# Two fused transformer layers: constants loaded one by one, fillers moved, last weight units taken row tile by row tile

### Which function is being tuned?

```
u = rms_norm(h, g_mix_pre);  qa, ka, va, qh, fh, ih, gh = split(u @ w_in)
ya = swa_with_sinks(qa, ka, va, sinks)         # 8 heads of 64, window of 128 rows
yh = hgrn2(qh, fh, ih, gh, lb, onorm_g)        # 4 heads of 128, chunks of 64 rows
h = h + rms_norm(concat(ya, yh) @ w_out, g_mix_post)
u = rms_norm(h, g_x_pre);  m = rms_norm(mem, g_mem)
h = h + rms_norm(cross_attention(u, m, wq, wk, wv, wo), g_x_post)   # 4 heads of 256
u = rms_norm(h, g_ffn_pre)
h = h + rms_norm((silu(u @ w_gate) * (u @ w_up)) @ w_down, g_ffn_post)
```

### Which lines change?

- The six loads of the second layer's constants, issued together on ScalarE's queue, are issued in four places between the panels wk1 and the attention, with a semaphore of their own for five of them.
- In the sliding-window attention one filler instead of two runs ahead of the rounds, so that each later filler comes one round later; in rounds 0, 1 and 8 it runs ahead of the turn of the probabilities. The rounds at which ScalarE and VectorE copy the results stay.
- The first two units of wv1 move from behind wout2 to before and behind the first turn of o2; the first unit of wo1 moves ahead of the last two of wo0.
- In wout2_1, wo1 and dn1 the last two units are multiplied for tile 0, then for tile 1. The norm behind them is done for each tile by itself (its own power on GpSimd), both halves of tile 0 before those of tile 1, and the transposes and stores follow in that order.
- In HGRN2's output the four matmuls of one kind come before those of the other.

```diff
+EARLIER = {"wout2_0": (("wv1", 0), ("wv1", 1)),
+           "wo0": (("wo0", 0), ("wo0", 1), ("wo1", 0))}
-LEAD = {"mla": 0, "swa": 2, "x": 0}
+LEAD = {"mla": 0, "swa": 1, "x": 0}
+WORK_FIRST = {"mla": (), "swa": (0, 1, 8), "x": ()}
-SWA_DENSE = (0, 1, 2, 3, 4, 5, 8, 10, 12, 14)
+SWA_DENSE = (0, 1, 2, 3, 4, 5, 6, 9, 11, 13, 15)
+BY_ROW_TILE = ("wout2_1", "wo1", "dn1")
...
             def panel(name, outs, step, before=None):
+                tail = units_of[name][-2:] if name in BY_ROW_TILE else []
                 for u in units_of[name]:
+                    if tail and u == tail[0]:
+                        continue
+                    if tail and u == tail[1]:
+                        for v in tail:
+                            pe.wait_ge(unit_ready, v + 1)
+                        for use in outs:
+                            for v in tail:
+                                hi, lo = halves_of_unit(v, nk)
+                                for kk in range(nk):
+                                    ins = step(units[v][1] + kk, use, hi[:, kk, :], lo[:, kk, :], False,
+                                               v == u and kk == nk - 1)
+                                if v == u:
+                                    fill(ins, use)
+                                elif use == outs[-1]:
+                                    ins.then_inc(w_used, 1)
+                        yield
+                        continue
...
+                if name in UNSCALED:
+                    ps_ = list(pairs or range(kt // 2))
+                    for p in ps_:
+                        claim(("turn", name, p), banks[p % 2] if banks else next_small())
+                    for t in range(T):
+                        for p in ps_:
+                            pe.wait_ge(res_ready, RES[BEFORE[name]] - 2 * T + 2 * t + p // 2 + 1)
...
+                    if n in WORK_FIRST[kind]:
+                        next(work, None)
                     turn_probs(r)
                     if n:
                         times_values(rounds[n - 1])
-                    next(work, None)
+                    if n not in WORK_FIRST[kind]:
+                        next(work, None)
...
-            turn("o2", lambda: mixed("swa", None), range(2))
+            wv1 = rows_steps("wv1", memT_hi, memT_lo, b=4)
+            next(wv1)
+            turn("o2", lambda: mixed("swa", None), range(2), (6, 7))
+            next(wv1)
             wout2_0 = rows_steps("wout2_0", hT_hi, hT_lo, turn_before("o2"), b=place[("wv0", 0)][0])
             next(wout2_0)
-            next(wout2_0)
-            turn("o2", lambda: pe.wait_ge(hgrn_out_ready, T), range(2, 4))
+            turn("o2", lambda: pe.wait_ge(hgrn_out_ready, T), range(2, 4), (6, 7))
             run(wout2_0)
             rows_panel("wout2_1", hT_hi, hT_lo)
-            wv1 = rows_steps("wv1", memT_hi, memT_lo, b=4)
-            next(wv1)
             next(wv1)
             turn("xpre", None, range(2), (6, 7))
-            next(wv1)
+            run(wv1)
             turn("xpre", None, range(2, 4), (6, 7))
-            run(wv1)
...
             attend("x", x_work())
             next(wo0)
             turn("xo", lambda: crossed(1), range(2, 4), (4, 5))
+            next(wo1)
             run(wo0)
-            rows_panel("wo1", hT_hi, hT_lo, b=0)
+            run(wo1)
...
             act.dma_start(k3[:, :], const[:, C_E1:C_END]).then_inc(in_k3, 16)
-            act.dma_start(onorm[:, :], a["hgrn_onorm_2"].partition_broadcast(P)).then_inc(in_k3, 16)
-            act.dma_start(sinks[:, :], a["sinks_2"].partition_broadcast(P)).then_inc(in_k3, 16)
-            for n, g in enumerate(("g_mix_post_2", "g_x_post_2", "g_ffn_post_2")):
-                act.dma_start(g_post[:, n, :], a[g].partition_broadcast(P)).then_inc(in_k3, 16)
             feed("wk1")
+            act.dma_start(sinks[:, :], a["sinks_2"].partition_broadcast(P)).then_inc(in_post, 16)
...
+            act.dma_start(onorm[:, :], a["hgrn_onorm_2"].partition_broadcast(P)).then_inc(in_post, 16)
             feed("fh")
...
             feed("qa")
+            for n, g in enumerate(("g_mix_post_2", "g_x_post_2", "g_ffn_post_2")):
+                act.dma_start(g_post[:, n, :], a[g].partition_broadcast(P)).then_inc(in_post, 16)
...
-                times_gain(1, 0)
-                variance(name)
-                times_gain(1, 1)
-                dve.wait_ge(rstd_ready, POW[name] + 1)
-                for p in range(2):
-                    c = slice(512 * p, 512 * p + 512)
-                    for t in range(T):
+                for t in range(T):
+                    r, n = SLOT[f"{name}0"], POW[f"{name}{t}"]
+                    dve.wait_ge(ssq_ready, c + T + t + 1)
+                    settle()
+                    dve.scalar_tensor_tensor(var[:, r, t:t + 1], ssq[:, c + T + t:c + T + t + 1], 1.0 / D, sums[:, t:t + 1],
+                                             ALU.mult, ALU.add).then_inc(var_ready, 1)
+                    times_gain(1, t)
+                    dve.wait_ge(rstd_ready, n + 1)
+                    for p in range(2):
+                        half = slice(512 * p, 512 * p + 512)
                         emptied(dve, (f"{panel_name}{p}", t))
-                        dve.scalar_tensor_tensor(res[:, t, c], row[:, t, c], rstd[:, POW[name], t:t + 1],
-                                                 res[:, t, c], ALU.mult, ALU.add).then_inc(res_ready, 1)
+                        dve.scalar_tensor_tensor(res[:, t, half], row[:, t, half], rstd[:, r, t:t + 1],
+                                                 res[:, t, half], ALU.mult, ALU.add).then_inc(res_ready, 1)
```

More of the change, by code:

```diff
@@ L211 @@
 POWS = ["ctx", "x1", "cq", "ckv", "ckvc", "mem", "ret", "x2", "final", "hgrn",
-        "mixpost", "xpre", "xpost", "ffnpre", "ffnpost"]
+        "mixpost0", "mixpost1", "xpre", "xpost0", "xpost1", "ffnpre", "ffnpost0", "ffnpost1"]
 POW = {name: n for n, name in enumerate(POWS)}
-POW_COLS = {"ret": 8, "hgrn": 8, "final": 4}
+SLOT_NAMES = [name for name in POWS if name[-1] != "1" or name == "x1"]
+SLOT = {name: n for n, name in enumerate(SLOT_NAMES)}
+POW_COLS = {**{f"{name}{t}": 1 for name in ("mixpost", "xpost", "ffnpost") for t in range(T)}, "ret": 8, "hgrn": 8, "final": 4}
 ROUNDS = ([("mla", t, h) for t in range(T) for h in range(MLA_H)]
@@ L281, in build @@
             continue
+        for other, n in EARLIER.get(name, ()):
+            _, kind_, _, nk_, cols_, sources_ = next(x for x in panels if x[0] == other)
+            add_unit(other, n * nk_, nk_, cols_, sources_, kind_)
         for n, k0 in enumerate(LATE_FIRST.get(name, range(0, kt, nk))):
+            if any((name, n) in early for early in EARLIER.values()):
+                continue
             add_unit(name, k0, nk, cols, sources, kind)
@@ L330, in build @@
         ssq = sb("ssq", [P, _sums])
-        var = sb("var", [P, len(POWS), NPOW])
-        rstd = sb("rstd", [P, len(POWS), NPOW])
+        var = sb("var", [P, len(SLOT), NPOW])
+        rstd = sb("rstd", [P, len(SLOT), NPOW])
         mhalf = sb("mhalf", [P, NPOW])
@@ L493, in build @@
         in_k3 = sem("in_k3")
+        in_post = sem("in_post")
         mhalf_ready = sem("mhalf_ready")
@@ L709, in three, with halves_of_unit @@
                 return pe.matmul(o, xl, yh, start=False, stop=last, skip_group_check=skip)
+            def halves_of_unit(u, nk):
+                slot = split_of[u] % NSPLIT
+                return (unit_view(w_hi[slot], u).rearrange("p (k n) -> p k n", k=nk),
+                        unit_view(w_lo[slot], u).rearrange("p (k n) -> p k n", k=nk))
             def panel(name, outs, step, before=None):
@@ L721, in panel @@
                     pe.wait_ge(unit_ready, u + 1)
-                    slot = split_of[u] % NSPLIT
-                    hi = unit_view(w_hi[slot], u).rearrange("p (k n) -> p k n", k=nk)
-                    lo = unit_view(w_lo[slot], u).rearrange("p (k n) -> p k n", k=nk)
+                    hi, lo = halves_of_unit(u, nk)
                     final = u == last_unit[name]
@@ L800, in turn @@
                     wait_src()
+                if name in UNSCALED:
[5 more added lines that the diff above has]
+                            pe.wait_ge(res_ready, RES[BEFORE[name]] - 2 * T + 2 * t + p // 2 + 1)
+                            o = ps(("turn", name, p))
+                            for kk in range(2):
+                                c = (kk * T + t) * P
+                                ins = pe.transpose(o[:, c:c + P], src(t, 2 * p + kk), ident)
+                            if t == T - 1:
+                                fill(ins, ("turn", name, p))
+                    return
                 for p in pairs or range(kt // 2):
@@ L803, in turn @@
                     o = claim(use, banks[p % 2] if banks else next_small())
-                    if name in UNSCALED:
-                        pe.wait_ge(res_ready, RES[BEFORE[name]] - 2 * T + T * (p // 2 + 1))
                     for kk in range(2):
```

(97 more changed lines are left out.)

### Where does the old version spend its time?

The page is one execution under the profiler, slowest core; times in us unless marked ns, Lnnn a source line. Parts: engine busy times, 40 slices in busy tenths (PEclk is TensorE's granted clock), DMA queues, the critical chain, the costliest instruction groups (busy, mean ns, idle before and its releaser), DMA issues. The chain is left out here.

```text
span 904.2 us, 13610 instructions
## 1 busy us (share of the span) xinstructions
PE 839.9 (93%) x5334; PEld 742.7 (82%) x5334; DVE 614.7 (68%) x952; ACT 459.1 (51%) x720; POOL 16.2 (2%) x21
## 2 busy tenths in 40 slices
PE   3799998799999999999998989989998899999996
PEld 2598787667899999998788967768977899999885
DVE  4956986979777777774566667558545766666543
ACT  5735365245546666664445575445644444444442
POOL 1001000000000000000000000000000000000000
PEclk9989999999999999999999999999999899999999
DMA  9932583457565666666557543225614365656641
GB/s 340 356 126 86 167 267 94 124 151 216 173 224 174 182 182 186 187 186 197 176 161 249 177 141 117 71 71 186 186 48 146 111 185 177 184 182 182 191 160 46
DMA packets 103511, 152.91 MB, mean 169 GB/s; under 512 B 6506, under 2 KB 55702, under 8 KB 103448
## 3 DMA queue, kind: packets, MB, share of 16 engines
q1 hardware_dynamic: 101160, 145.48, 51.5%
q10 hardware_dynamic: 2288, 6.57, 1.9%
HBM read 150.97 MB, written 1.05 MB: 168 GB/s over the span
## 5 line engine op out<-in xcount | busy, mean ns | idle before, releaser
L1873 DVE TENSOR_TENSOR w_lo<-raw,w_hi 128x1024 fp32r<-128x1024 f32 (+1 forms) x244 | 293.1, 1213 | 175.6 <-ACT w_hi L1367 174.7
L1367 ACT ACTIVATE w_hi<-raw 128x1024 fp32r<-128x1024 f32 (+1 forms) x244 | 252.5, 1048 | 213.9 <-PE bank L709 115.3
L784 PE MATMUL bank<-hT_hi,w_hi 128*128 128x256 f32 x864 | 245.7, 284 | 4.7 <-DVE w_lo L1873 4.4
L785 PE MATMUL bank<-hT_lo,w_hi 128*128 128x256 f32 x864 | 245.3, 284 | 0.0
L786 PE MATMUL bank<-hT_hi,w_lo 128*128 128x256 f32 x864 | 245.2, 284 | 0.0
L784 PEld LDWEIGHTS bank<-hT_hi,w_hi 128*128 128x128 f32 x864 | 166.7, 193 | 5.5 <-issue 4.2
L785 PEld LDWEIGHTS bank<-hT_lo,w_hi 128*128 128x128 f32 x864 | 166.7, 193 | 0.0
L786 PEld LDWEIGHTS bank<-hT_hi,w_lo 128*128 128x128 f32 x864 | 166.7, 193 | 0.0
L707 PE MATMUL bank<-w_hi,hT_hi 128*128 128x512 f32 (+2 forms) x224 | 87.7, 392 | 10.3 <-DVE hT_lo L1936 3.7
L709 PE MATMUL bank<-w_hi,hT_lo 128*128 128x512 f32 (+2 forms) x224 | 85.9, 383 | 0.0
L708 PE MATMUL bank<-w_lo,hT_hi 128*128 128x512 f32 (+2 forms) x224 | 85.9, 383 | 0.0
(11 more groups left out here) (332 smaller groups left out, 1190.1 us busy)
## 6 DMA issues: line engine op xcount, KB each, us to landing
raw<-w_up_dram SPq DMA_DIRECT2D x132, 256.0 KB, 3.6
raw<-w_ada_dram SPq DMA_DIRECT2D x48, 512.0 KB, 4.8
raw<-w_down_dram SPq DMA_DIRECT2D x44, 512.0 KB, 4.1
raw<-w_in_dram SPq DMA_DIRECT2D x40, 512.0 KB, 4.6
raw<-w_gate_dram SPq DMA_DIRECT2D x44, 256.0 KB, 3.2
raw<-w_out_dram SPq DMA_DIRECT2D x16, 512.0 KB, 3.4
raw<-wk_x_dram SPq DMA_DIRECT2D x8, 512.0 KB, 4.2
raw<-wv_x_dram SPq DMA_DIRECT2D x8, 512.0 KB, 3.4
```

The source lines that it names most:

```text
L784: pe.matmul(o, hi[:, c:c + P], xh[:, k, :], start=f, stop=False, skip_group_check=True)
L785: pe.matmul(o, hi[:, c:c + P], xl[:, k, :], start=False, stop=False, skip_group_check=True)
L1367: act.activation(unit_view(w_hi[n % NSPLIT], u), unit_view(raw[u % NRAW], u), ACT.Copy).then_inc(w_hi_ready, 1)
L1873: dve.tensor_tensor(unit_view(w_lo[n % NSPLIT], u), unit_view(raw[u % NRAW], u), unit_view(w_hi[n % NSPLIT], u).bitcast(F32), ALU.subtract ...
```

### What were the times without the change?

| what | before |
|---|---|
| time, median of 3 runs | 911.49 us (907.62 to 912.02) |
| the profiled execution's own time | 905.98 us |
| its span | 904.2 us |
| TensorE matmul busy | 839.9 us, 93% |
| VectorE busy | 614.7 us, 68% |
| ScalarE busy | 459.1 us, 51% |
| mean granted TensorE clock | 0.985 |
| read from HBM | 150.97 MB, 168 GB/s |

### What was predicted before the run?

TensorE, busy nearly throughout from 455 to 904 us, was taken to bound the second layer; -2.5 + 0.5 - 3 - 4.2 - 1 gave about -10, taken as -8 for new waits: 903.5 us, 8 times in 10 between 896.5 and 910.

### Faster or slower?

The edit cost 1.9% of the run time.

| | time (median) | ratio to before, 95% interval |
|---|---|---|
| before | 909.56 us (905.92 to 912.02) | |
| with the change | 924.87 us (924.27 to 929.01) | 1.0193 [1.0167, 1.0218] |

The change makes the kernel slower by 1.9%; 903.5 us were forecast. Lines of the kernel after are 16 to 64 higher: L821 answers to L784, L723 to L707, L1072 to L1023, L848 to L809, L2556 to L2492.

What follows compares the result with a forecast made beforehand.

Steps and rivals of the forecast that it cites:

- The later fillers: Sliding-window attention: fillers come one round later, copies keep their rounds, so ScalarE waits before the next exponential; 3 us charged.
- The bad case that the prediction named: Six delayed ScalarE copies each stop TensorE 1.5 to 2 us, norm behind the mixer uncovered by 4 us: 917 us.
- The constants loaded in four places: fh and qa panels: spreading the gains' loads removes about 2.5 of TensorE's 5.5 us wait for split weights.
- A weight unit ahead of the turn of the probabilities in the attention's first two rounds: Sliding-window attention: TensorE waits 4.5 us for probabilities, mostly in the first two rounds; the unit wins about 2.5 us.
- The two units of wv1 moved ahead of and behind the first turn of o2: Behind sliding-window attention, 589 to 607 us: 4 us back; 1 us lost at 618 to 632, where they are missing.
- The last two weight units of a panel taken row tile by row tile: Panel ends: tile 0 done 12 matmuls, 2.8 us, earlier; two additions instead of four behind the last matmul; end gains 1.7.
- the norm ahead of the last feed-forward part: Stretch 698 to 716 us, with 3.5 us waiting for the residual and a clock of 0.81: gains 2.5 us.
- The unit of wo1 moved between the turns of cross-attention: Cross-attention: the unit of wo1 put between the turns gains 1 us.

### Why was the prediction wrong?

The forecast was 903.5 us, from about 10 us of net gains less 2 for new waits; measured were 924.87 against 909.56 us, ratio 1.0193 [1.0167, 1.0218].

The main cause: each filler of the sliding-window attention was put one round later, and the copies, squares and state updates on ScalarE and VectorE that read the fillers' results were left at their rounds. Before, a filler had a round to finish; now the two engines reach the copy while TensorE is still at the filler, stand there, and make the next exponential late, for which TensorE then waits. With these copies alone put one round later, and TensorE's order untouched, the attention took 61.00 us instead of 81.05 and the kernel 907.5 us instead of 924.87.

The steps, one by one:

- The later fillers, the step that failed most. The prediction saw the mechanism ("ScalarE then stands waiting for that round's filler before the next exponential") and charged 3 us. It cost 20.05 (81.05 - 61.00). TensorE's waits for probabilities in the attention are 14.9 us (11.0 + 3.9) with the change and 2.9 (1.0 + 1.9) with the copies moved: 12.0 of it. The clock is a second part that the charge left out: the four units of wv0, which are fillers of the attention, took 4.35, 5.36, 4.50 and 4.41 us with the change, 18.6 together, and 2.94, 2.94, 2.94 and 2.86, 11.7 together, with the copies moved; 6.9 of it. VectorE, which the prediction named and then left out of the argument, is in it too: its state update stood 6.50 us for products of the same round, and TensorE waited 2.91 us behind it. The bad case that the prediction named, six delayed copies at 1.5 to 2 us each and a norm uncovered by 4 us, had the right mechanism and was too small as well; put into the prediction's own sum, these prices give about 910 to 915 us and not the 917 that it named.
- The constants loaded in four places: 2.5 us of gain was forecast, and the four panels ahead of the attention (fh, qa, qh, kva) took 54.14 us instead of 48.25. The missed step is a wait: VectorE waits for all five small loads ahead of its scan (the running sum in HGRN2's decay), and the three gain loads are issued only in the last 2.3 us before it gets there (from 501.86 us, it stands from 504.16). Of the five tensors the scan reads none. VectorE stood there 7.7 us, and the split weights of the qh panel behind it came 7.5 us late. With the wait alone put just ahead of the attention this work took 47.87 us, and the kernel 919.41 us. So the later loads by themselves won 0.4 us, and 0.1 with the copies moved as well (48.16), not 2.5: TensorE waited 3.6 us for split weights instead of 5.5, but the clock of the stretch was 0.96 instead of 1.00. Of those 5.5 us, only the longest piece (3.4) lay in the fh and qa panels. The Trainium skill, "Trainium Kernel Development and Optimization", section Key Constraints, says that loads issued from different engines' queues run on the same 16 DMA engines and interleave. The trace is in line with it: the three gain loads, issued by ScalarE, took 5.4, 6.8 and 8.5 us to land between weight loads of the same size, issued by SyncE, whose median was 4.2; but the loss hung on where the wait stood, not on that.
- A weight unit ahead of the turn of the probabilities in the attention's first two rounds: 2.5 us forecast, from a wait of 4.5 us that was said to lie mostly there. Only 1.90 of the 4.5 did, in the first round; the second round's 1.51 is counted in another row, as turned probabilities, and 1.37 lay in the cross-attention. With the copies moved the attention took 61.00 us, and with the old order of the fillers 62.00, both at full clock. So the new order with its copies is worth 1.0.
- HGRN2's output: the prediction has no term for it. Its matmuls sorted by kind take 2.05 and 2.06 us where the alternating ones took 3.07 and 3.10, together 2.1 us of gain. That is most of the 2.4 by which the attention with the old order, 62.00, is shorter than the 64.40 before.
- The two units of wv1 moved ahead of and behind the first turn of o2: 4 us of gain were forecast, less 1 of loss behind wout2. The stage from the attention to wq took 41.7 to 41.9 us instead of 42.80 in three of the five changed kernels, where the clock stayed at 1.00, and 44.4 to 44.5 in the two in which it fell to 0.92: 1 us of gain or 1.6 of loss. In all of them TensorE has a new wait of 3.1 us for a unit of wout2, which ScalarE splits only behind the second turn's copies; the moved filler shifted the gap rather than closing it.
- The last two weight units of a panel taken row tile by row tile: at the end 1.7 us were forecast and 1.75 came. In the norm ahead of the last feed-forward part 2.5 us were forecast and 0.9 were lost, in all five changed kernels alike. Tile 0 is done 12 matmuls earlier there too, but ScalarE stands 3.13 us for a split slot ahead of its squares, since the last two units are now held until the end of the panel, and then squares both tiles one behind the other. Behind the last panel no unit follows, and there is no such wait. This is read from the trace; no run took it apart.
- The unit of wo1 moved between the turns of cross-attention: 1 us forecast; from the first scores to the end of wo1 it is 41.2 us instead of 43.0, 1.8 less. Ahead of it wq lost 1.6, 1.1 of it in two new waits for weights, for which the prediction had no term; why they came is not shown.

With the copies one round later and the wait for the gains just ahead of the attention the kernel took 903.25 us, ratio to before 0.9930 [0.9902, 0.9958]. That this is near the forecast of 903.5 doesn't bear out its terms: several gains were too large, and the 2.1 us of HGRN2 were not in it.

### What carries over to other kernels?

Where one engine's work is listed by round, and the readers of its results have round numbers of their own, a shift of the list is a shift of every reader; look for each reader's distance in rounds, and price a distance of zero by the whole chain reader, next exponential, next matmul, and by the clock behind the gap. When a load is moved later, look for every wait on its semaphore in every engine's program, and put each just ahead of the first instruction that reads the data. Work held back to free one tile early also holds its buffers; see who stands in line for them.

### What did the runs show of the hardware?

The granted clock fell behind gaps of TensorE of 1.5 to 2.9 us that stood close together: 0.89 over the attention, and 1.00 in the same stage once TensorE's waits for probabilities there were down from 14.9 to 2.9 us. A single gap did not always do it. In the kernel before, TensorE waited 3.36 us in the fh panel and the stage stayed at 1.00; and behind the 3.1 us wait for a unit of wout2, the same in all five changed kernels, matmuls of 512 columns started 0.43 us apart in two of them and 0.23 in three. What decided between the two is not shown. At the lower of the two levels (1.2 GHz) matmuls of 512 columns started 0.43 us apart, at the higher (2.4 GHz) 0.23. The Trainium skill, "TensorE: Matmul & The Clock Gate", section "Wait — 56ns, not 53.3ns?", gives 426.7 and 215.7 ns for 512 columns; the trace agrees at the lower level and stands a little above at the higher.

Eight matmuls of 128 output rows and eight of 64 output rows, in f32, took 3.07 us in turns of two, and 2.05 us sorted by kind, at a clock of 1.00 in both. With sixteen of the second kind it was 3.10 and 2.06. Beside the order, the change starts the accumulation in the bank once and no longer once per head; no run told the two apart.
